# Gathering an expert's rows onto 128 partitions with every fourth one empty, in a mixture-of-experts block

### Which function is being tuned?

```python
def expert_block(args):                      # xb: rows of the tokens that chose expert e
    xb, e = args
    h = xb @ w_mlp1[e] + b_mlp1[e]           # 1024 -> 2048
    glu, lin = jnp.split(h, 2, axis=-1)
    glu = jnp.minimum(glu, SWIGLU_LIMIT)
    lin = jnp.clip(lin, -SWIGLU_LIMIT, SWIGLU_LIMIT)
    a = glu * jax.nn.sigmoid(SWIGLU_ALPHA * glu) * (lin + 1)
    return a @ w_mlp2[e] + b_mlp2[e]         # 1024 -> 1024

xs = t[row_tok]                              # gather
ys = lax.map(expert_block, (xs, blk_e))
out = jnp.zeros((T, D)).at[row_tok].add(ys * row_gate[:, None])
```

### What was edited?

The gather gets 128 slots instead of 96: partition 4y+g takes slot 32g+y of the piece for g = 0, 1, 2, and partition 4y+3 gets a number that no token has, so it stays empty. The one-hot matrix is wider by 128 columns for this order, `dispatch` has four more products for it, and `slots` computes the row numbers for 128 partitions in their new order, ahead of the scatter's. The eight transposes of `turn` become eight ordinary products, of which the moving operand is the identity with its columns picked in steps of four, so that the turned rows come out in the old order. The scatter of the results stays as it was.

```diff
--- before.py
+++ after.py
@@ -89,7 +89,9 @@
 K_W = K_SEG + P
 
 B_TRI, B_ONE, B_SLOT = 0, 128, 256
-HOT = NG * P + CAP
+SPREAD = NG * P + CAP
+HOT = SPREAD + P
+NO_SLOT = 16384.0
 B_TOK = B_SLOT + HOT
 B_W = B_TOK + TT * 3
 
@@ -1007,7 +1009,10 @@
                         pe.matmul(bank[5][:, 4 * g:4 * g + 3], t.hot[:, j, g * P:(g + 1) * P], t.bring[:, j, bass.ds(e, 1), 3:6].rearrange("p a n -> p (a n)"),
                                   start=(j == 0), stop=(j == TT - 1))
                 for j in range(TT):
-                    mm = pe.matmul(bank[5][0:CAP, 32:39], t.hot[:, j, NG * P:], t.bring[:, j, bass.ds(e, 1), 0:7].rearrange("p a n -> p (a n)"),
+                    pe.matmul(bank[5][:, 4 * NG:4 * NG + 3], t.hot[:, j, SPREAD:], t.bring[:, j, bass.ds(e, 1), 0:3].rearrange("p a n -> p (a n)"),
+                              start=(j == 0), stop=(j == TT - 1))
+                for j in range(TT):
+                    mm = pe.matmul(bank[5][0:CAP, 32:39], t.hot[:, j, NG * P:SPREAD], t.bring[:, j, bass.ds(e, 1), 0:7].rearrange("p a n -> p (a n)"),
                                    start=(j == 0), stop=(j == TT - 1), tile_position=(0, 0))
                 mm.then_inc(t.s_disp, 1)
 
@@ -1018,13 +1023,15 @@
                     mm = pe.matmul(bank[PY[half]][:, FC:], t.pick[:, :], t.b1all[:, half * FC:(half + 1) * FC], start=True, stop=True)
                 mm.then_inc(t.s_spread, 1)
 
+            spread = ident.rearrange("p (y g) -> p g y", g=4)[:, 0:NG, :]
+
             def turn(i):
 
                 pe.wait_ge(t.s_gather, i * 16 + 16)
                 for c in range(2):
                     for x in range(4):
                         k = 4 * c + x
-                        mm = pe.transpose(bank[PX[c]][:, x * CAP:(x + 1) * CAP], t.xg[:, k * P:(k + 1) * P], ident[0:CAP, 0:CAP])
+                        mm = pe.matmul(halves(bank[PX[c]][:, x * CAP:(x + 1) * CAP], G), t.xg[:, k * P:(k + 1) * P], spread, start=True, stop=True)
                     mm.then_inc(t.s_xt, 1)
 
             def up(k, g):
@@ -1147,18 +1154,21 @@
             def slots(i, chain, base):
 
                 dve.wait_ge(t.s_disp, i + 1)
-                chain.add(dve.tensor_copy(t.slot[:, :, :], bank[5][:, 0:12].rearrange("p (a n) -> p a n", n=4)[:, :, 0:3]))
+                chain.add(dve.tensor_copy(t.slot[:, :, :], bank[5][:, 0:4 * NG + 4].rearrange("p (a n) -> p a n", n=4)[:, :, 0:3]))
                 dve.tensor_copy(t.rowf[:, 0:7], bank[5][0:CAP, 32:39]).then_inc(t.s_slots, 1)
                 chain.sync(0, base)
                 dve.wait_ge(t.s_slots, i + 2)
                 row, spare = t.rowf[:, 7:8], t.rowf[:, 8:9]
+                token, none = t.grow[:, 0:1], t.grow[:, 1:2]
+                chain.add(dve.tensor_tensor(token, t.slot[:, NG, 0:1], t.slot[:, NG, 1:2], ALU.add))
+                chain.link(dve.tensor_scalar(none, t.slot[:, NG, 2:3], -SKIPPED, SKIPPED, ALU.mult, ALU.add), base)
+                dve.scalar_tensor_tensor(t.gidx[:, :], token, 0.25, none, ALU.mult, ALU.add).then_inc(t.s_gidx, 1)
                 chain.add(dve.tensor_tensor(row, t.rowf[:, 0:1], t.rowf[:, 1:2], ALU.add))
                 chain.link(dve.tensor_scalar(spare, t.rowf[:, 2:3], -SKIPPED, SKIPPED, ALU.mult, ALU.add), base)
-                dve.scalar_tensor_tensor(t.gidx[:, :], row, 0.25, spare, ALU.mult, ALU.add).then_inc(t.s_gidx, 1)
                 chain.add(dve.tensor_tensor(spare, spare, t.rowf[:, 6:7], ALU.add))
-                chain.link(dve.tensor_tensor(t.slot[:, :, 0], t.slot[:, :, 0], t.slot[:, :, 1], ALU.add), base)
+                chain.link(dve.tensor_tensor(t.slot[:, 0:NG, 0], t.slot[:, 0:NG, 0], t.slot[:, 0:NG, 1], ALU.add), base)
                 chain.add(dve.tensor_tensor(t.srow[:, bass.ds(i, 1)], row, spare, ALU.add))
-                chain.link(dve.tensor_tensor(t.sgate[:, bass.ds(i * NG, NG)], t.slot[:, :, 0], t.slot[:, :, 2], ALU.add), base)
+                chain.link(dve.tensor_tensor(t.sgate[:, bass.ds(i * NG, NG)], t.slot[:, 0:NG, 0], t.slot[:, 0:NG, 2], ALU.add), base)
 
             def pick(i):
 
@@ -1205,7 +1215,7 @@
                 dve.wait_ge(t.s_bias, x + 1)
                 dve.tensor_tensor(half, half, bank[b][:, :], ALU.add).then_inc(t.s_acc, 1)
             turn(0)
-            STEPS = 3 + 7 + 2 * NG
+            STEPS = 3 + 9 + 2 * NG
             with dve.Fori(0, n) as i:
                 step, base = Chain(dve, t.s_step), i * STEPS
                 find(i + 1, step, base)
@@ -1344,7 +1354,7 @@
 
         ring, ring_r = rounded("ring", [P, 4096])
         t.wring, t.wlo = halves(ring[:, :], D), halves(ring_r[:, :], D)
-        t.xg = ring[0:CAP, 0:1024]
+        t.xg = ring[:, 0:1024]
         t.xe = halves(ring[:, 1024:1792], CAP)
         t.hb = halves(ring[:, 1792:3328], 2 * FC)
         t.sig = halves(ring[:, 3328:4096], FC)
@@ -1387,7 +1397,8 @@
         t.cnt, t.more, t.run, t.below = (sb(x, [P, E]) for x in ("cnt", "more", "run", "below"))
         t.tmp, t.listcol, t.lists = sb("tmp", [P, 4]), sb("listcol", [P, LIST]), sb("lists", [1, LIST * P], I32)
         t.bring = sb("bring", [P, TT, E, 8], BF16)
-        t.slot, t.rowf, t.gidx, t.sidx = sb("slot", [P, NG, 3]), sb("rowf", [CAP, 9]), sb("gidx", [CAP, 1], I32), sb("sidx", [CAP, 1], I32)
+        t.slot, t.rowf, t.sidx = sb("slot", [P, NG + 1, 3]), sb("rowf", [CAP, 9]), sb("sidx", [CAP, 1], I32)
+        t.grow, t.gidx = sb("grow", [P, 2]), sb("gidx", [P, 1], I32)
         t.srow, t.sgate = sb("srow", [CAP, 64]), sb("sgate", [P, NG * 64])
         t.bank = [ctx.enter_context(nc.psum_tensor(f"bank{i}", [P, 512], F32)) for i in range(8)]
 
@@ -1538,7 +1549,8 @@
     kb[:, B_ONE:B_ONE + P] = 1.0
     for g in range(NG):
         kb[:, B_SLOT + g * P:B_SLOT + (g + 1) * P] = g * G + token[None, :]
-    kb[:, B_SLOT + NG * P:B_SLOT + HOT] = np.arange(CAP)
+    kb[:, B_SLOT + NG * P:B_SLOT + SPREAD] = np.arange(CAP)
+    kb[:, B_SLOT + SPREAD:B_SLOT + HOT] = np.where(p % 4 < NG, p % 4 * G + p // 4, NO_SLOT)
     for j in range(TT):
         kb[:, B_TOK + 3 * j:B_TOK + 3 * j + 3] = np.stack([np.full(P, 4 * P * j), 4 * p, np.ones(P)], 1)
     return kf, kb
```

### What does the profiler show before the change?

One profiled execution on the slowest core, in us unless ns is written; L12 is line 12 of the kernel. 1 busy time (PEld: TensorE's weight loads), 2 busy tenths in 40 slices (PEclk: granted clock), 3 DMA queues, 4 the chain that ended last, 5 costly groups with the idle time before them and its releaser, 6 DMA issues. The chain is left out here.

```text
span 1637.4 us, 35454 instructions
## 1 busy us (share of the span) xinstructions
PE 1453.3 (89%) x13337; PEld 778.5 (48%) x13338; DVE 760.1 (46%) x1812; ACT 545.0 (33%) x1035; POOL 292.7 (18%) x188
## 2 busy tenths in 40 slices
PE   5899998599997688899999999999889898999981
PEld 2688875366776233443344334434433343344430
DVE  6899976889313623322233232323323332323236
ACT  3432223655323023333223322332332233223323
POOL 4344557411462000000000000000000000000000
PEclk8999998799999699999999999999999999999996
DMA  4223231111229189999999999999999999999995
GB/s 153 77 90 103 90 103 39 39 39 39 99 97 376 73 328 409 417 404 385 367 374 411 414 406 406 397 408 405 414 411 391 414 400 407 398 394 395 414 396 226
DMA packets 50465, 475.17 MB, mean 290 GB/s; under 512 B 7937, under 2 KB 8193, under 8 KB 25857
## 3 DMA queue, kind: packets, MB, share of 16 engines
q1 hardware_dynamic: 42000, 455.71, 69.6%
q0 software_dynamic: 7280, 16.79, 2.9%
q10 hardware_dynamic: 1152, 2.24, 0.4%
HBM read 466.71 MB, written 16.78 MB: 295 GB/s over the span
## 5 line engine op out<-in xcount | busy, mean ns | idle before, releaser
L1034 PE MATMUL bank<-big,ring 128*32 128x512 f32 x4992 | 562.4, 602 | 22.3 <-issue 18.0
L1034 PEld LDWEIGHTS bank<-big,ring 128*32 128x32 f32 x4992 | 156.4, 111 | 379.4 <-issue 371.8
L1060 PE MATMUL bank<-big,mix 128*32 128x256 f32 x4992 | 302.0, 394 | 11.9 <-DMA big<-in_d_w 11.9
L1060 PEld LDWEIGHTS bank<-big,mix 128*32 128x32 f32 x4992 | 169.7, 113 | 115.0 <-issue 19.4
L993 ACT ACTIVATE mix<-bank,sgate 32x256 f32<-32x256 f32 x384 | 178.4, 465 | 69.5 <-PE bank L1060 42.9
L981 ACT ACTIVATE ring<-ring 128x256 f32<-128x256 f32 x96 | 40.0, 416 | 463.5 <-DVE ring L1183 463.5
L957 POOL DMA_INDIRECT y_rows<-mix,sidx x32 | 30.4, 949 | 890.7 <-ACT mix L993 890.7
L435 PE MATMUL bank<-mix_r,sm_r 128*128 128x512 f32 x344 | 141.5, 411 | 15.6 <-POOL uT_r L234 10.1
L673 DVE SCALAR_TENSOR_TENSOR bank<-big,chan,bank 128x512 f32<-128x512 f32 x224 | 148.2, 748 | 0.0
L435 PE MATMUL bank<-mix_r,ring_r 128*128 128x512 f32 x344 | 136.6, 397 | 0.0
L435 PE MATMUL bank<-uT_r,sm_r 128*128 128x512 f32 x344 | 136.5, 397 | 0.0
(11 more groups left out here) (264 smaller groups left out, 1657.9 us busy)
## 6 DMA issues: line engine op xcount, KB each, us to landing
big<-in_d_w SPq DMA_DIRECT2D x192, 2048.0 KB, 17.8
ring<-in_d_dense SPq DMA_DIRECT2D x67, 512.0 KB, 3.3
big<-y_rows SPq DMA_DIRECT2D x2, 2048.0 KB, 19.6
xT<-in_d_xT SPq DMA_DIRECT2D x4, 512.0 KB, 9.2
uT<-in_d_x SPq DMA_DIRECT2D x1, 2048.0 KB, 9.8
u_rows<-xT SPq DMA_DIRECT2D x4, 512.0 KB, 16.9
xT<-y_rows SPq DMA_DIRECT2D x1, 2048.0 KB, 12.8
xT<-y_rows SPq DMA_DIRECT2D x4, 512.0 KB, 5.6
```

The costliest lines, as they stand in the source:

```text
L1034: mm = pe.matmul(halves(bank[g][c * G:(c + 1) * G, :], FC), t.xe[:, k, g * G:(g + 1) * G], cols, start=(k == 0), stop=(k == KB - 1), tile_ ...
L1060: mm = pe.matmul(bank[PY[g % 2]][c * G:(c + 1) * G, 0:FC], t.aT[:, g, x, b * G:(b + 1) * G], t.w2[:, b, x, c * FC:(c + 1) * FC], start=(b ...
```

### What were the times without the change?

| what | value |
|---|---|
| median of 3 runs | 1637.37 us (1636.08 to 1640.5) |
| the profiled execution, its own time | 1639.19 us |
| its span in the profile | 1637.4 us |
| busy: TensorE matmul, VectorE, ScalarE, GpSimd | 1453.3, 760.1, 545.0, 292.7 us |
| mixture stage | from about 557 us to about 1600 us |
| DMA in 700 to 1560 us | mean 401 GB/s |

### What was predicted before the run?

The prediction took TensorE to almost set the expert stage's pace, with the weight stream about 3% in hand. It summed 1637 + 30 (added products) + 3 (gather) - 15 (taken back) = 1655 us, range 1620 to 1688.

### Faster or slower?

Run time went up by 3.0%.

The changed kernel takes 1685.53 us (1684.31 to 1686.67) against 1638.88 us of the kernel before, a ratio of 1.0298 with a 95% interval of 1.0269 to 1.0327: slower by about 47 us. The profiled execution has a span of 1684.9 us.

The account below looks back on a forecast made before the run.

Parts of the forecast that it names:

- TensorE is the bound, the weights come close behind: Expert stage: TensorE busy 28.6 to 31.8 of every 32 us, almost setting the pace; weight stream about 3% in hand.
- added time mostly count: TensorE's queue: time added mostly counts, 0.93 x 32 = 30 us; time removed counts only until weights are late.
- about 15 us: Expert stage: taken back where experts run against the weight stream or rows spread over more engines land sooner.
- The turning products cost 0.8 us more an expert: TensorE's turning: 16 records instead of 8, priced at the transposes' 0.09 us spacing, about 0.8 us more.
- Four more dispatch products, 0.13 us: TensorE's dispatch: four more products at the pace of the twelve (0.45 us) add 0.13 us.
- VectorE's wider comparison: VectorE: comparison grows from 128x480 to 128x608, 0.4 us, and is off the path, as is POOL.
- The gather lands no earlier, perhaps 0 to 3 us later: Gather: 128 slots instead of 96 cost 0 to 14 x 3 = 42 us, of which 0 to 5 us counted.
- rows are cheap and slots dear: Gather: median landing 12.1 us, yet the last one, with no rows to fetch, still took 10.4 us.
- 1.5 us for each of 14 waits: TensorE after gather waits: slower turning and down records, within at most 24.7 + 14 x 1.5 = 46 us.
- The strongest way to the other side: Gather over all 16 DMA engines lands 3 us earlier, 46 us go against 30 added: about 1622 us; faster 0.29.

Follow-up runs that it names:

- plain order: Against the 128-slot gather with transposes (1617.2 us), only slots 0 to 95 lie on partitions 0 to 95, last 32 partitions empty: 1634.1 us, ratio to before 0.9989.

### Why the kernel became slower, and where the prediction went wrong

The kernel was forecast to become 18 us slower and became 47 us slower. The direction and the range held, the size did not.

**The cause.** TensorE sets the pace of the expert stage, and the eight turnings of an expert's rows, which lie in its queue between the up and the down products, went from 0.88 us to 2.98 us. Two parts of that were separated by runs. Eight ordinary f32 products on contiguous columns take 2.02 us, with 96 as with 128 partitions; the kernel before with only this exchanged took 1669.7 us, 34 us more. Reading the moving operand at every fourth number brings 2.02 to 2.98 us; with the columns side by side the changed kernel took 1652.8 us instead of 1685.5. With transposes in place of the products, the order restored in the copies out of PSUM and all the rest of the change kept, it took 1617.2 us. So the products cost 68 us (1685.5 less 1617.2: 36 for their form as ordinary products, 33 for the step of four numbers; the records alone are 30 and 31 us for 32 experts), and the rest of the change gains 18 us (1635.2 less 1617.2). That makes 50 us where 47 were measured; the median of the kernel before itself lay between 1635.2 and 1638.9 us beside the different runs.

**TensorE is the bound, the weights come close behind: right, with a size missed.** The prediction had added time mostly count, and it did: 70 us added in the queue, 47 us in the result. It gave back "about 15 us" for the weight stream and an earlier gather, with about 3% in hand in that stream (by its own two rates, 418 and 401 GB/s, it is 4%). The traces have 27 us given back: the matmuls' waits for weights, 16.2 us, are gone, and those for the gather fell from 24.7 to 13.6 us.

**The turning products cost 0.8 us more an expert: the step that failed.** The step left out a slower pace of the new records and any cost of the way the moving operand is read. They cost 2.10 us more, 0.88 to 2.98. The prediction found rightly that an ordinary f32 product has two records and a transpose one, then gave the new records the transposes' spacing of 0.09 us. Record after record, 2.02 us less one record's own 0.275 us, over 15, is 0.116 us for contiguous columns, and likewise (2.98 - 0.35) / 15 = 0.175 us for every fourth one. The bias product in the trace of before was half a warning. Its 4 records of 256 columns in 1.11 us (less one record's own 0.38) are 0.24 us apart, 0.95 ns a column, which gives 0.09 us for 96 columns again. But its weight loads take 0.19 us each, against 0.14 us for a transpose's. Whether they are what holds the new records at 0.116 us no run separates. With the measured 2.10 in place of 0.8 the prediction's own sum would be 1655 + 32 x 1.3 = 1697 us, and with 27 us given back instead of 15, and no later gather, 1682 us.

The step in the moving operand was not weighed at all. At 0.175 us for 96 columns its records take 1.8 ns a column, about twice the bias product's 0.95; by this estimate a longer operand could lose more than half as much again, which no run here shows. The Trainium skill ("SBUF — State Buffer", in "Door 1: The DMA port swizzle") says that SBUF has lines of 16 bytes, that at least two accesses should fall on one line for full rate, and that each move to a new line is penalised. By that rule every fourth f32, one access to a line, is slow, and every second, two to a line, is not; the runs agree, 2.98 us against 2.03 us, with 2.02 us for contiguous columns. The same note puts the stride that is free at 4 fp32; read as a step of four numbers, that is not what the 2.98 us show, and the measurement decides.

On the form, the Trainium skill ("FP8 and Floating Point Precision", "TensorE Precision Notes") says that true FP32 makes four passes through the array. The traces show two records where a transpose has one; whether each of them holds two passes no row shows. The Trainium skill's page "TensorE: Matmul & The Clock Gate" ("Terms") calls the transpose mode 4 times faster for FP32; here, at 96 columns, a product takes 2 x 0.116 = 0.232 us against 0.091 us for a transpose ((0.88 - 0.25) / 7), so 2.6 times, and the measurement decides.

**Four more dispatch products, 0.13 us: near.** They cost 0.09 us, 3 us in all. VectorE's wider comparison (0.43 us each instead of 0.40) and POOL stayed off the path, as forecast.

**The gather lands no earlier, perhaps 0 to 3 us later: wrong in sign, small in size.** It lands in 11.6 us instead of 12.1. The reading behind it, that rows are cheap and slots dear, does not hold up: it rested on the last gather, which has no rows and took 10.4 us in the kernel before, but the same empty gather with 128 slots landed in 5.3 us in the changed kernel, and the first gather of the kernel before, issued at 557 us with 96 slots while the DMA share was 0.23 (558 to 563 us), in 4.2 us. So the 10.4 us were not the price of the slots; what they were, no run separates. What the prediction's sum left out is how much half a microsecond is worth here. With the new gather and transposes, plain order took 1634.1 us, a ratio to before of 0.9989 (0.9971 to 1.0006), and every fourth partition empty 1617.2 us, 0.9885 (0.9865 to 0.9906). So nearly all of the gain of 18 us is the placement's. Between the two the gather landed in 12.2 against 11.6 us, TensorE's waits for it were 30.0 against 24.6 us, and the granted clock was 0.954 against 0.961. The clock of a span tells how long TensorE stood at its lower level of 1.2 GHz: 2 x 0.046 x 1632 = 150 us against 2 x 0.039 x 1615 = 126 us, and 24 us less there give back at most half, 12 us. With the 5.4 us of waits that makes at most 17 us, an estimate that fits the measured distance but is not separated by a run. In the timelines about 6 us of the 12 can be seen: slow turning and down records right behind a wait for the gather, 5 times of 16 in plain order and once of 15 with every fourth partition empty. It was 7 times of 14 in the kernel before and 6 of 13 in the changed one. The length of the wait does not decide it: in the kernel with transposes 48 down records took 4.48 us behind a wait of 1.99 us and 2.80 behind one of 2.37, in the changed kernel 4.44 behind one of 0.79. The prediction's 1.5 us for each of 14 waits was an upper bound, and half of them had none of it.

**The strongest way to the other side** was told as a gather that spreads its rows and takes all waits and slow stretches away, against 30 us of added work, 1622 us. Its direction held in the kernel with transposes, which reached 1617.2 us; there the waits for the gather stayed (24.6 us), and those for weights and most of the slow stretches went. That its time lies near 1622 us is chance: it added 10 us and not 30 ((1.09 - 0.88 + 0.09) x 32). In the changed kernel the 70 us of added work covered it.

**Left open:** why the waits for weights vanished even in plain order (1634.1 us); why the waits for the gather fell to 13.6 us in the changed kernel but stayed at 24.6 us with transposes, with the same median landing of 11.6 us; and which DMA engines carry the rows in either placement. The Trainium skill ("DMA: Bandwidth & Descriptors", "The descriptor swizzle") lets the engine of a 128-partition transfer change with every fourth partition; that fits a placement in fours being better than plain order, but no row here shows an engine's load.

### What carries over to other kernels?

Turn f32 data with a transpose and settle the order in the copy out of PSUM, if that copy is off the path: eight transposes of 128 columns took 1.09 us, eight ordinary products of 96 columns 2.02 us, and the copies, 0.49 and 0.56 us in either order, took the odd one without lengthening the kernel. Never price an f32 product by a transpose's record; take the spacing from an ordinary product of the same size, and count a moving operand read in 16-byte steps half as much again at 96 columns. Do not take the time of one gather without rows for the price of its slots: it was 10.4 us in one kernel and 5.3 us, with more slots, in the other. And judge the parts of a change apart: here an 18 us gain lay hidden under a 68 us loss.

### What was not expected of the hardware?

- An f32 moving operand at every fourth number (16 bytes) took 0.175 us a record of 96 columns, at every second (8 bytes) and side by side 0.116 us.
- Where the rows of an indirect gather lie on the partitions moved the whole kernel by 1.0% (1634.1 against 1617.2 us) with equal instructions and equal bytes.
- An indirect gather in which every row was skipped landed in 10.4 us in the kernel before and in 5.3 us, with more slots, in the changed one; those with rows landed in 12.1 and 11.6 us at the median.
- The down products right behind the turning ran slowly only where TensorE had waited for the gather, but not behind every such wait: 7 of 14 in the kernel before, 1 of 15 with transposes. There they took 4.48 us behind a wait of 1.99 us (granted clock 0.66) and 2.80 behind one of 2.37 (granted clock 1.00).
